# Weight splits, scan exponents and last-stage loads rearranged in a hybrid scan and mixture-of-experts step

**Profile.** One profiled execution on the slowest core, in us unless ns is written; L12 is line 12 of the kernel. 1 busy time (PEld: TensorE's weight loads), 2 busy tenths in 40 slices (PEclk: granted clock), 3 DMA queues, 4 the chain that ended last, 5 costly groups with the idle time before them and its releaser, 6 DMA issues. The chain is left out here.

```text
span 4801.9 us, 98648 instructions
## 1 busy us (share of the span) xinstructions
PE 4380.0 (91%) x38679; PEld 2817.3 (59%) x38680; DVE 2460.7 (51%) x3095; ACT 1948.5 (41%) x2342; POOL 1062.5 (22%) x1085
## 2 busy tenths in 40 slices
PE   6999999995765999699999999999999999999992
PEld 3444555544754667465666666666666666666661
DVE  5461000006986556656554546664676646446545
ACT  6121222214653111545443545554556545335442
POOL 1000000004662000022222222232223222222223
PEclk7999999997877999799999999999999999999996
DMA  7212222213345443456553546774677646346537
GB/s 290 72 59 72 82 80 75 80 48 105 100 119 186 139 137 114 179 174 223 176 169 105 184 152 232 249 246 145 201 261 250 224 153 217 115 142 195 193 108 256
DMA packets 246124, 756.99 MB, mean 158 GB/s; under 512 B 21376, under 2 KB 111040, under 8 KB 192800
## 3 DMA queue, kind: packets, MB, share of 16 engines
q1 hardware_dynamic: 194944, 595.27, 34.8%
q0 software_dynamic: 48512, 151.28, 12.5%
q10 hardware_dynamic: 2592, 9.44, 0.5%
HBM read 623.50 MB, written 132.42 MB: 157 GB/s over the span
## 5 line engine op out<-in xcount | busy, mean ns | idle before, releaser
L2065 PE MATMUL e_po<-e_w2h,e_aT 128*64 128x512 f16 x5088 | 797.2, 380 | 11.4 <-ACT e_aT L1934 11.2
L2065 PE MATMUL e_pg<-e_w1b_h,e_xT 128*64 128x512 f16 x5088 | 797.8, 380 | 6.8 <-DVE e_w1b_l L1995 6.6
L2065 PE MATMUL e_pg<-e_w1a_h,e_xT 128*64 128x512 f16 x5088 | 796.7, 380 | 4.0 <-ACT e_xT L1938 2.5
L1894 POOL DMA_INDIRECT ffn<-e_out,e_dcur x159 | 330.4, 2078 | 1143.0 <-ACT e_out L1945 846.1
L597 PE MATMUL p_acc<-hT_hi,p_wh 128*128 128x512 f16 (+1 forms) x1440 | 516.1, 358 | 9.6 <-DVE p_wl L488 9.6
L2065 PE MATMUL e_pg<-e_w1b_l,e_xT 128*64 128x512 f16 x2544 | 521.7, 380 | 0.0
L2065 PE MATMUL e_po<-e_w2l,e_aT 128*64 128x512 f16 x2544 | 521.5, 380 | 0.0
L2065 PE MATMUL e_pg<-e_w1a_l,e_xT 128*64 128x512 f16 x2544 | 521.3, 380 | 0.0
L598 PE MATMUL p_acc<-hT_lo,p_wh 128*128 128x512 f16 (+1 forms) x1440 | 516.0, 358 | 0.0
L599 PE MATMUL p_acc<-hT_hi,p_wl 128*128 128x512 f16 (+1 forms) x1440 | 516.0, 358 | 0.0
L2065 PEld LDWEIGHTS e_po<-e_w2h,e_aT 128*64 128x64 f16 x5088 | 356.6, 110 | 206.2 <-issue 15.1
(11 more groups left out here) (311 smaller groups left out, 7170.4 us busy)
## 6 DMA issues: line engine op xcount, KB each, us to landing
e_raw<-w_gate_up SPq DMA_DIRECT2D x256, 1024.0 KB, 7.2
e_raw<-w_down SPq DMA_DIRECT2D x128, 1024.0 KB, 7.0
proj<-p_ob POOLq DMA_DIRECT2D x32, 1152.0 KB, 4.6
m_w<-w_ada SPq DMA_DIRECT2D x12, 2048.0 KB, 12.2
p_raw<-w_in SPq DMA_DIRECT2D x36, 512.0 KB, 3.6
o_all<-proj SPq DMA_DIRECT2D x9, 2048.0 KB
e_bias<-b_gate_up SPq DMA_DIRECT2D x64, 256.0 KB
n_x<-x SPq DMA_DIRECT2D x18, 512.0 KB, 12.5
```

Of the source, the lines that this page charges most:

```text
L1894: pool.indirect_dma_start(ffn_rows, bass.IndirectOffsetOnAxis(ap=dcur[:], axis=0), out[:], None, compute_op=ALU.add).then_inc(out_done, 16)
L2065: mm = nc.tensor.matmul(to[HALF[h]], stationary(q), w(h), start=on, stop=off)
```

**Old kernel.**

| what | value |
|---|---|
| time, median of 3 runs | 4807.55 us (4796.95 to 4809.34) |
| the profiled execution: its time, its span | 4803.5 us, 4801.9 us |
| busy share of the span: TensorE, VectorE, ScalarE, GpSimd | 91%, 51%, 41%, 22% |
| VectorE busy from 1200 to 1240 us, in the scan | 38.30 of 40 us |
| ScalarE's wait for the first gate tile of the scan | 7.63 us |
| VectorE's busy time from 4680 us to the end at 4802 us | 72.18 us |
| mean granted TensorE clock | 0.951 |

**Computes.**

```python
def trunk_layer(x, mod, s0, grid, ...):
    h = rms_norm(x, norm1) * (1 + scale1) + shift1
    q, f_fwd, f_bwd, iv, og, pu, ga, gb = jnp.split(h @ w_in, IN_SPLITS, axis=-1)
    y_a, s_fin = hgrn2_mixer(q, f_fwd, f_bwd, iv, og, lb, hgrn_norm, s0)
    y_b = pool_mixer(pu, w_pool, pool_scale, grid)
    merged = sigmoid(ga) * (y_a @ w_branch_a) + sigmoid(gb) * (y_b @ w_branch_b)
    x = x + gate1 * (merged @ w_out)
    h2 = rms_norm(x, norm2) * (1 + scale2) + shift2
    return x + gate2 * moe_ffn(h2, ...), s_fin       # then one final rms_norm

def step(S, inp):              # one chunk of 32 tokens of the scan, two directions, four heads
    qc, kc, vc, gc = inp
    cum = jnp.cumsum(gc, axis=2)
    ...
    o = scores @ vc + (qc * exp(cum)) @ S
    S = exp(last) * S + (kc * exp(last - cum)).T @ vc
```

**Patch.** The four value blocks of the projection are no longer loaded and split together at the end: two of them (slots 2 and 3, unused till then) are loaded at the start and split ahead of the "f" section, the other two take their turn in the ring. The scan's queue asks for the first gates ahead of the constants. The scan's exponents go from VectorE to GpSimd (as sums of pairs in place of a short scan), the kh products from GpSimd to VectorE. The scan output's sum of both directions goes from GpSimd to VectorE. The combine stage finds its constants and the first 16 tiles of x1 in tiles that the expert stage's queue has filled at its end, and has 4 buffers in place of 3. The diff is cut to its core.

```diff
@@ stage_projection, sync
                 load(0)
+                sp.dma_start(raw[:, 2:4], io["w_in"][IV0 + 2:IV0 + 4].rearrange("b p k m -> p b k m")).then_inc(iv_in, 16)
...
-                with sp.Fori(1, NP) as i:
+                with sp.Fori(1, NP + 1) as i:
                     load(i)
-                sp.wait_ge(wl_ready, 2 * NP + 2)
-                sp.dma_start(raw[:], io["w_in"][IV0:IV0 + 4].rearrange("b p k m -> p b k m")).then_inc(raw_in[0], 16)
@@ scalar (vector alike); the If around split in pair() goes too
+                act.wait_ge(iv_in, 16)
+                nc.scalar.mul(wh[:, 2:4], raw[:, 2:4], W_SCALE).then_inc(iv_hi, 1)
                 for first, pairs, kind in SECTIONS:
...
-                act.wait_ge(acc_ready, 2 * NP * NG + NG)
-                nc.scalar.mul(wh[:], raw[:], W_SCALE).then_inc(wh_ready, 1)
+                split(2 * NP + 1, NP, 1)
@@ vector
-                nc.vector.scalar_tensor_tensor(wl[:], raw[:], W_SCALE, wh[:], ALU.mult, ALU.subtract).then_inc(wl_ready, 1)
+                split(2 * NP + 1, 1)
@@ stage_scan, sync
-                for dst, src in ((mask[0], "mask_f"), (mask[1], "mask_b"), (reset[0], "reset_f"), (reset[1], "reset_b"),
-                                 (ident, "ident"), (st0[0], "state_f"), (st0[1], "state_b")):
+                for r in range(2):
+                    load_proj(f_in[r], W * (1 + r), tile_of(r, 0, 0, False), r, 0)
+                for dst, src in ((reset[0], "reset_f"), (reset[1], "reset_b")):
                     sp.dma_start(dst[:], io[src]).then_inc(consts, 16)
+                for r in range(2):
+                    load_proj(q_in[r], 0, tile_of(r, 0, 0, False), r, 0)
+                for dst, src in ((ident, "ident"), (mask[0], "mask_f"), (mask[1], "mask_b"), (st0[0], "state_f"), (st0[1], "state_b")):
+                    sp.dma_start(dst[:], io[src]).then_inc(consts, 16)
@@ gpsimd: exponents(*nxt) is called between the qx and the qh products
+                def exponents(j, u):
+                    s = j * 2 + u
+                    for r in range(2):
+                        pool.wait_ge(cum_ready[r], s + 2)
+                    add = lambda out, a, b, op=ALU.add: nc.gpsimd.tensor_tensor(out, a, b, op)
+                    rh = lambda t: t.rearrange("p r h c -> p (r h) c")
+                    X, e, to = cross(sx), rh(ends[:]), rh(four(sx, IN))
+                    last = [at(ex[r], LAST[r], r) for r in range(2)]
+                    for r in range(2):
+                        add(ends[:, r], mids[:, r], last[r])
+                        add(X[:, r, :, 0:7:3], mids[:, r, :, 1:CPT], last[r][:, :, 0:3])
+                    pool.drain()
+                    nc.gpsimd.tensor_copy(to[:, :, 0:1], e[:, :, 0:1])
+                    add(to[:, :, 1:2], e[:, :, 0:1], e[:, :, 1:2])
+                    add(to[:, :, 3:4], e[:, :, 2:3], e[:, :, 3:4])
+                    add(rh(X[:, :, :, 4:5]), rh(X[:, :, :, 3:4]), rh(X[:, :, :, 6:7]))
+                    pool.drain()
+                    add(to[:, :, 2:3], to[:, :, 1:2], e[:, :, 2:3])
+                    add(to[:, :, 3:4], to[:, :, 1:2], to[:, :, 3:4])
+                    add(rh(X[:, :, :, 1:3]), rh(X[:, :, :, 3:5]), rh(X[:, :, :, 0:1]).to_broadcast([P, 2 * HEADS, 2]))
+                    pool.drain()
+                    for r in range(2):
+                        add(four(sx, QS)[:, r], four(sx, IN)[:, r], last[r], ALU.subtract)
+                    pool.drain()
+                    add(rh(four(sx, KE)), to[:, :, CPT - 1:CPT].to_broadcast([P, 2 * HEADS, CPT]), rh(four(sx, QS)),
+                        ALU.subtract).then_inc(sx_ready, 1)
-                        pool.wait_ge(tr_ready[r], s + 1)
-                        scaled(chunks(kh[r]), chunks(kt[r]), factor(four(fac[:, u], KE), r, 0, CPT), CPT).then_inc(kh_ready[r], 1)
@@ vector: exponents() and its calls go; sums() waits for sx_ready; queries_keys() ends with
+                    dve.drain()
+                    dve.wait_ge(fac_ready, s + 1)
+                    for r in range(2):
+                        dve.wait_ge(tr_ready[r], s + 1)
+                        v = four(fac[:, u], KE)[:, r]
+                        v = v if r == 0 else v[:, :, ::-1]
+                        nc.vector.tensor_tensor(chunks(kh[r]), chunks(kt[r]), v.unsqueeze(3).to_broadcast([P, HEADS, CPT, CHUNK]),
+                                                ALU.mult).then_inc(kh_ready[r], 1)
@@ stage_hgrn_out: total_of() from gpsimd to vector, called ahead of scale(t + 1)
-                    nc.gpsimd.tensor_tensor(total[:, t], total[:, t], other[:, t], ALU.add).then_inc(sum_ready, 1)
+                    nc.vector.tensor_tensor(total[:, t], total[:, t], other[:, t], ALU.add).then_inc(sum_ready, 1)
@@ stage_experts, sync, at the end of its program
+                for v in range(2):
+                    sp.dma_start(keep["g2"][:, v], mrows[v, 3].partition_broadcast(P)).then_inc(held_in, 16)
+                sp.dma_start(keep["fn"][:], io["final_norm"].partition_broadcast(P)).then_inc(held_in, 16)
+                for i in range(HELD // 2):
+                    sp.wait_ge(wl_ready, E * CHUNKS + min(i, RING - 1) + 1)
+                    sp.dma_start(x1_pair(keep, i), io["x1"][bass.ts(i, 2 * P), :].rearrange("(c p) d -> p c d", p=P)).then_inc(held_in, 16)
+                sp.wait_ge(held_in, 16 * (3 + HELD // 2))
@@ stage_combine (HELD = 16)
-        BUF = 3
+        BUF = 4
...
-                    sp.dma_start(r[:, u], io["ffn"][t * P:(t + 1) * P, :]).then_inc(r_in[u], 16)
-                    sp.dma_start(x1[:, u], io["x1"][t * P:(t + 1) * P, :]).then_inc(r_in[u], 16)
+                    sp.dma_start(r[:, t % BUF], io["ffn"][t * P:(t + 1) * P, :]).then_inc(r_in[t % BUF], 16)
...
-                    if t == 0:
-                        dve.wait_ge(rows_in, 48)
...
+                    held = x1_pair(keep, t // 2)[:, t % 2] if t < HELD else x1[:, t - HELD]
+                    nc.vector.tensor_tensor(y[:, u], y[:, u], held, ALU.add).then_inc(y_r, 1)
```

More of the change, by code:

```diff
@@ L339, in stage_projection @@
         scale_r = sem("o_scale_r")
+        iv_in, iv_hi, iv_lo = sem("p_iv_in"), sem("p_iv_hi"), sem("p_iv_lo")
         F_AT = F0 + 4
@@ L429, in pair @@
                         n = i * 2 + u
[L430 to L434, removed]
+                        split(n + 1, i + u, 1 - u)
                         if peeled and u == 1:
@@ L469, in _ @@
                         pair(i, kind)
-                act.wait_ge(raw_in[0], NP * 16 + 16)
-                act.wait_ge(acc_ready, 2 * NP * NG + NG)
-                nc.scalar.mul(wh[:], raw[:], W_SCALE).then_inc(wh_ready, 1)
+                split(2 * NP + 1, NP, 1)
                 with act.Fori(0, NT // 2) as i:
@@ L558, in pair @@
                         n = i * 2 + u
[L559 to L563, removed]
+                        split(n + 1, 1 - u)
                         if peeled and u == 1:
@@ L578, in pair @@
                             dve.sem_inc(f_free, 1)
+                dve.wait_ge(iv_hi, 1)
+                nc.vector.scalar_tensor_tensor(wl[:, 2:4], raw[:, 2:4], W_SCALE, wh[:, 2:4], ALU.mult, ALU.subtract).then_inc(iv_lo, 1)
                 for first, pairs, kind in SECTIONS:
@@ L585, in _ @@
                         pair(i, kind)
-                dve.wait_ge(wh_ready, 2 * NP + 1)
-                nc.vector.scalar_tensor_tensor(wl[:], raw[:], W_SCALE, wh[:], ALU.mult, ALU.subtract).then_inc(wl_ready, 1)
+                split(2 * NP + 1, 1)
             @block.tensor
@@ L618, in _ @@
                         one(i, u)
-                pe.wait_ge(wl_ready, 2 * NP + 3)
+                pe.wait_ge(wl_ready, 2 * NP + 4)
+                pe.wait_ge(iv_lo, 1)
                 pe.sem_inc(iv_used, 2)
@@ L649, in stage_scan @@
         khT, scm = sb("s_khT", [P, W]), sb("s_scm", [P, W])
-        lm, head0 = one("s_lm", [P, 2, HEADS, CPT]), one("s_head0", [P, 32])
         ends, mids = one("s_ends", [P, 2, HEADS, CPT]), one("s_mids", [P, 2, HEADS, CPT])
@@ L709, in _, with load_proj @@
             def _(sp):
-                for dst, src in ((mask[0], "mask_f"), (mask[1], "mask_b"), (reset[0], "reset_f"), (reset[1], "reset_b"),
-                                 (ident, "ident"), (st0[0], "state_f"), (st0[1], "state_b")):
+                def load_proj(dst, row, t, r, u):
+                    sp.dma_start(dst[:, u].rearrange("p (h t) -> p h t", h=HEADS),
+                                 io["proj"][row:row + W, bass.ts(t, P)].rearrange("(h p) t -> p h t", p=P)).then_inc(qf_in[r][u], 16)
+                for r in range(2):
[5 more added lines that the diff above has]
+                for dst, src in ((ident, "ident"), (mask[0], "mask_f"), (mask[1], "mask_b"), (st0[0], "state_f"), (st0[1], "state_b")):
                     sp.dma_start(dst[:], io[src]).then_inc(consts, 16)
@@ L716, in body @@
                         t = tile_of(r, j, u, latent)
+                        if isinstance(j, int) and j * 2 + u == 0:
```

(77 more changed lines are left out.)

**Outcome.** Run time went down by 0.91%.

The changed kernel takes 4757.75 us (median of 4 runs, 4752.33 to 4760.78), the kernel before in its four runs 4802.38 us. The ratio is 0.9909, 95% interval 0.9894 to 0.9923, so 0.9% faster: some 44 us. The profiled executions stand at 4801.9 and 4750.6 us, 51.3 us apart, 7 us more than the medians.

| stretch | before, us | after, us | won |
|---|---|---|---|
| start of the launch to the scan stage's first instruction on VectorE | 1108.8 | 1105.9 | 2.9 |
| from there to the first cumulative sum | 14.9 | 12.3 | 2.6 |
| from there to the scan output stage | 286.2 | 263.1 | 23.1 |
| scan output, to the first product of the merge | 92.1 | 86.2 | 5.9 |
| merge and dispatch, to the first expert product | 542.4 | 543.0 | -0.6 |

A forecast was written before the change was run, and what follows sets the result against it. The expert stage fills most of the span and the change acts outside it, with VectorE setting the scan step; 7 + 4 + 16 + 8 = 35, less 1 for the early split: 4807.5 - 34 = 4773 us, range 4738 to 4797.

The forecast's parts named there:

- The step: Scan step: a loop through VectorE and GpSimd of 14.6 us, taken as 14.5 against 15.4; 16 us gained over 18 steps.
- The strongest way to slower: Scan: tiny GpSimd operations wait for VectorE, 0.6 us or more each; loop 18 us, scan loses 45, end 4834; slower: 0.07.
- Scan output: Output stage: sums move to VectorE, full at 4.3 us a tile; their 0.7 cancels what its scaling loses; nothing gained.
- Projection: Ahead of the value matmuls: TensorE's idle 9.5 us falls to some 2.6, one block being left to split; 7 us gained.
- The early split: Projection: splitting value blocks beforehand may give 1 or 2 us back; 1 is taken off the sum.
- Scan start: Start of the scan: ScalarE's 7.6 us wait for first gates shrinks, VectorE still waits for all constants; about 4 us gained.
- Last stage: Combine stage: constants and most of x1 load under the experts; about 8 us gained, pace of 3.9 us a tile stays.

**Why the prediction was right.**

The prediction was 4773 us, range 4738 to 4797, faster by over 0.3% with a chance of 0.79. The time is 4757.75 us: right way, in the range, 15 us below the likeliest case. It had forecast a gain of 34 us, and about 44 came; the other 5 us are the kernel before, which took 4802.38 us over four runs and not the 4807.55 that the forecast started from. Its terms missed in both directions, so that the total came this near is in part luck: in the profiles the projection and the scan's start gave 5.5 us where 10 were forecast, the scan 23.1 for 16, the scan output 5.9 for nothing.

**Main cause.** Half of the gain lies in the scan: from its first cumulative sum on it takes 263.1 us in place of 286.2, because the step falls from 15.40 to 14.08 us. Two kinds of work changed places there. The small per-chunk exponents went from VectorE, which was busy nearly all the time, to GpSimd, and the products kh (keys times their factors) from GpSimd to VectorE. With the scan's arithmetic alone put back, the kernel took 4779.26 us, 26 us slower by the ratios (0.9963 against 0.9909). The trade has two halves, and the scan stage of four kernels, counted here from the first partial sum of the gates, shows how they work together (all four have the new load order; the kernel before takes 288.8 us by this count):

| scan stage, us | kh on GpSimd | kh on VectorE |
|---|---|---|
| exponents on VectorE | 287.3 | 286.2 |
| exponents on GpSimd | 278.0 | 264.3 |

With the exponents on VectorE, its full queue sets the step: it is busy for 189 to 191 of the 200 us from 1150 us on and waits for no other engine, and moving kh is worth 1 us. With the exponents on GpSimd, the step is a loop through both engines. As long as kh stands on GpSimd, it lies in that loop together with qx (the products of the queries for the scores across chunks), and the step is 14.86 us; with kh on VectorE the loop takes another way, through VectorE's sums, and the step is 14.08: 14 us over the stage.

**The step, predicted from a loop of 14.6 us and taken as 14.5 (16 us gained).** The loop was forecast as VectorE's second pair of queries and keys, kh and cumulative sums, then GpSimd's tiny operations and one qh (the first of its two products of the queries for the state), then VectorE's first queries and keys again. The mechanism was right, the trace has that very loop; the gain was 23 us, since its terms were sized too high in sum (14.6 for 14.08). Predicted and measured: kh 2.6 and 1.61; tiny operations on GpSimd 4 and 3.19; sums 4.1 and 4.08; qh 1.1 and 1.19. Two terms were too low: first queries and keys 1.4 and 1.93, the second pair 1.4 and 2.08, because one product of each pair on VectorE is held up while GpSimd runs qh or qx (1.41 and 1.32 us in place of 0.68). The miss on kh is the largest: 1.0 us a step.

**The strongest way to slower: each tiny operation of GpSimd waits for VectorE and takes 0.6 us or more, and the step grows to 18 us.** It did not happen: most take 0.2 us, although VectorE runs the state and the mask at the same time. It was a real danger all the same. With the qh products put ahead of the exponents in GpSimd's program, the tiny operations met the queries and keys, one took 2.57 us, and the step was 14.33 us, no better than 14.08, though VectorE's wait of 0.87 us for qh had been taken away: GpSimd, with 0.58 us of waiting left in a step, then set the pace.

**Scan output, predicted to win nothing.** This step failed: the stage is 5.9 us shorter. The sum of the two directions had moved from GpSimd to VectorE, and the prediction let its 0.7 us a tile cancel what VectorE's scaling by the norm no longer waits. The groups of VectorE in that stage, the scaling before and three groups after:

```profile
L1113 DVE TENSOR_TENSOR h_scaled<-o_all,h_rstd 128x512 f32<-128x512 f32 x18 | 27.4, 1522 | 3.2 <-POOL h_rstd L1103 3.1
...
L1120 DVE TENSOR_TENSOR h_scaled<-o_all,h_rstd 128x512 f32<-128x512 f32 x18 | 12.4, 689 | 3.0 <-POOL h_rstd L1109 3.0
L1125 DVE TENSOR_TENSOR h_hl<-h_y,h_hl 128x512 f16<-128x512 f32 x18 | 12.3, 682 | 0.1
L1114 DVE TENSOR_TENSOR o_all<-o_all 128x512 f32<-128x512 f32 x18 | 12.2, 684 | 4.9 <-PEq L2284 4.9
```

The scalings give back 15.0 us, the sums cost 12.2, so 2.8 us of the 5.9 are VectorE's busy time: the scaling loses 0.83 us a tile, more than the 0.7 that were forecast to cancel. By position, 4.1 us are won between the first and the last tile (from 1421.4 to 1489.3 us before, from 1391.2 to 1455.0 after), 1.5 ahead of the first tile and 0.3 behind the last. No run put this sum back alone.

**Projection, predicted 7 us, less 1 because two value blocks are loaded and split early.** TensorE's idle time ahead of the value products fell by 5.8 us (9.5 to 3.7), as the remaining single block needs 3.7 us and not the 2.6 assumed. The early split costs nothing that shows: the first store of a block behind it is issued at 361.0 to 365.1 us in the six kernels that have it, and at 361.2 and 364.0 in the two that don't. Only 2.9 us arrive: the changed kernel's execution was 1.0 us behind already at 361 us, and loses 1.7 us from there to 393 us, where the mean granted clock is 0.94. With the projection alone put back the clock is also 0.94 there, and one kernel with the new projection has 1.00: the dip comes with and without the change of the projection.

**Scan start, predicted 4 us, for asking for the first gates ahead of the constants.** 2.6 us came. Counted from the stage's start, ScalarE's logarithms begin 4.2 us earlier (7.4 us in place of 11.6), but VectorE waits 8.7 us for the last constant, as the list of VectorE's waits has it:

```profile
DVE s_mids L881 <- DMA s_st<-state_b: 8.7, 1, 8.7
```

**Last stage, predicted 8 us from its constants and most of x1 being loaded under the experts, with the pace unchanged.** 7.8 us came, and the pace of 3.8 to 3.9 us a tile stayed. With the last stage alone put back, the time from the last expert product to its first product was 19.5 us again, against 11.6 (19.4 in the kernel before).

**The experts**, which the sum left alone, are 9.3 us shorter in the changed kernel's profile. Six kernels with the same expert code range over 2653.7 to 2662.9 us, so a difference of nearly this size comes between executions without any change of that code. The two with the old loads (2663.0 and 2664.9 us) lie at and just above the end of that range: whether the new loads at the end of the experts also shorten them a little stays open. The profiles differ by 51 us and the medians by 44 because the changed kernel's profiled run is the fastest of its four, 5.4 us under their median, and that of the kernel before 1.1 us over its own.

**What to carry to other kernels.**

When work moves from a full engine to one with room, draw the loop that it closes: sum the hand-overs once round, not each engine's load. Here the two halves of a trade were worth 9 us and 1 us alone and 23 us together, so they have to be tried together. And before taking a wait out of such a loop, look at what its end will run beside: the wait for qh had kept the tiny operations clear of VectorE's products, and without it GpSimd's own queue became the limit.

**What the runs showed of the hardware.**

Which operations of VectorE and GpSimd hinder each other goes, in these traces, with where VectorE's operands lie. Beside the state update and the mask, which read one operand from PSUM, an 8- to 32-element operation of GpSimd takes 0.20 to 0.25 us. Beside products of two SBUF operands the two hold each other up: a product of VectorE took 1.41 us in place of 0.68 beside GpSimd's qh, and VectorE's scaling in the scan output fell from 1522 to 689 ns when GpSimd's sum was gone. By the Trainium skill, page "SBUF — State Buffer", section "Who interferes with whom", a VectorE instruction with two SBUF inputs contends with a GpSimd instruction that reads SBUF, and one with at most one SBUF input, outside the two-port modes, does not; the traces here agree on both.

I had not expected that GpSimd can be kept out through a row of instructions: its 8-element operation took 2.57 us while four products of VectorE, 0.68 us each, went by back to back, and did not get in between them.

TensorE's granted clock can fall for a moment inside the projection. As a mean from 362 to 393 us it was 0.94 in six kernels (the changed one, and those with the scan's arithmetic, the projection, the last stage, the order of qh, or only the exponents altered); it was 1.00, so 2.4 GHz throughout, in that stretch with kh back on GpSimd and in the kernel before. The fall is one short stretch at 1.2 GHz: in the changed kernel the mean is 0.74 from 362 to 366 us, 0.84 to 370, and 1.00 again after that, and 1.7 us are lost. Just before, from 358 to 366 us, TensorE had stood idle for 1.9 us, but so it had in the kernel before and with kh back on GpSimd, which kept 1.00. What decides it is open.
